# One decoder layer on eight cores: feature-major products with 32-column weights, index scores in row halves, a ninth weight place, memory units spread further

## The chip, the cores and the metric

The kernel runs on the 8 cores of one Trainium2 chip, two dies of four cores. Each core computes 64 of the 512 tokens (with a halo of two) and streams all the weights from HBM for itself; the cores exchange nothing. The metric is the device time in microseconds (us) of the slowest core.

## What is computed

One decoder layer for 512 tokens of width 2048, in float32, cut to what matters here:

```
u = rms_norm(x)
q, k, v, qi, ki, wi, s, ga, gb = split(u @ w_in)        # 1024, 256, 256, 1024, 64, 16, 512, 2048, 2048 columns
dots = einsum('qhd,sd->qhs', qi, ki)                    # 16 index heads of 64
idx  = einsum('qh,qhs->qs', wi, relu(dots))             # top-128 keys of each query are kept
y_a  = attention(q, k, v, kept keys, position bias)     # 8 heads of 128, 2 key/value heads
y_b  = s5(s): scan over 32 groups of 64 states, gelu, g * sigmoid(g @ w_glu + b_glu)
x   += (sigmoid(ga) * (y_a @ w_a) + sigmoid(gb) * (y_b @ w_b)) @ w_out
x   += cross_attention(rms_norm(x), k and v from rms_norm(mem) @ w_kv)     # mem: 256 rows
x   += conv_ffn(rms_norm(x))                            # up 2 x 5632, width-3 convolution, silu, down
out = rms_norm(x)
```

## The kernel before

The weights are one stream of 257 units (`STREAM`, L109 on), each of up to 2048 columns by 128 rows, 1 MB. SyncE loads them in a fixed order (`ORDER`, `LOADS`), each into a place (`SLOT`); a load waits until the unit that used the place before is done on TensorE (`units_done`). There are 7 ring places, and further ones that open when an area comes free: one in `x_area` from the `gb` units on, later three in `late` and `keys_area`, five in `s5_area`, two more in `x_area`: 18 in all. TensorE takes the units in stream order, and small jobs of other parts of the layer are put by hand between them.

The stages, in order of time: the `s` units (full products of all 512 tokens); eight rounds of one `keys` unit and two `q` units; eight rounds of one `values` unit and two `ga` units, with the index scores between them (`idx`, `ga_jobs`); 16 `gb` units with mask, logits, softmax and weighing between them; then `memory_unit`s (`m`, 16 in all: keys and values of the cross-attention) among `wa` (8), `glu`, `wb` (4) and `wo` (16); then `cq`, `co`, `up` (88 units) and `down` (44).

`q`, `ga`, `gb`, `wa` and `wb` are feature-major: `feature_unit` (L425) takes the weights as the stationary operand and the core's 66 tokens (`WIN`) as the moving one. A unit of these has 16 blocks of 128 columns; each block is written as two products of 64 columns, into the halves of a bank. There are 16 + 16 + 16 + 8 + 4 = 60 such units. A float32 product stands in the trace as two weight loads and two matmuls, so one unit is 64 matmuls and 64 weight loads. `cq`, `wo`, `co`, `up` and `down` are token-major (`run`): stationary operands of 32 tokens, in four column groups of the array.

`dots` (L508) makes the index scores of one set of 32 tokens and four heads: for that, `qi` holds each head of 64 rows in a tile of 128 rows whose other half was set to zero, and `kit` holds the 64 key rows twice. ScalarE takes the relu of each result (`score_dots`), VectorE weighs and adds.

The `s`, `keys`, `values` and `m` weights are split into a high and a low part in place: ScalarE writes the high one (`split_high`), VectorE the low one (`split_low`, and `split_memory` for `m`), and TensorE makes three products of them. ScalarE's and VectorE's order of work around the `gb`, `m`, `wa` and `wb` units is written out by hand, one call after the other. In that order, four `m` units stand ahead of the first `wa` unit (`M_FIRST`), with `weigh(5)`, `s5_out(2)` and the two halves of `s5_drive` 3 between them:

```python
            memory_unit(0)
            weigh(5)()
            memory_unit(1)
            s5_out(2)()
            memory_unit(2)
            s5_drive_half(3, 0)
            memory_unit(3)
            s5_drive_half(3, 1)
```

Of the kernel before, what the change touches and what calls it, by code (L numbers as in the profile page):

```python
# [31 lines left out]
P = 128  # L32
D = 2048
T = 512
KD = D // P
# [3 lines left out]
IH, ID = 16, 64  # L39
# [20 lines left out]
G = 4  # L60
# [48 lines left out]
M_FIRST, M_LAST = 4, 3  # L109
# [26 lines left out]
S5_SLOTS, LATE_SLOTS, MEM_SLOTS = 5, 3, 2  # L136
X_SLOT = RING
FIRST_S5 = X_SLOT + 1
# [5 lines left out]
def open_slots(u):  # L144

    ring = list(range(RING))
    if u < END["gb"]:
        return ring + [X_SLOT] if u >= END["values"] + RING else ring
    if STREAM[u][0] == "m":
        return ring  # L150
    late = list(range(FIRST_LATE, FIRST_MEM)) if u >= AT["wa"] + RING + 1 else []
    s5 = list(range(FIRST_S5, FIRST_LATE)) if u >= AT["glu"] + RING + 1 + LATE_SLOTS else []
    mem = list(range(FIRST_MEM, SLOTS)) if u >= END["m"] + FIRST_MEM else []
    return late + s5 + mem + ring + ([X_SLOT] if u < AT["up"] + KD else [])
# [17 lines left out]
def layer(nc, wstream, xt, memt, params, xrows, gfinal, b_re, b_im, c_re, c_im, rel, onehot, strips, out):  # L172
    ctx = ExitStack()
    with ctx:
# [57 lines left out]
        qt, qi = carve(queries, [SETS, HEADS, S], [IH, WIN])  # L232
# [5 lines left out]
                 + [x_area[:, mem_places:mem_places + WIDE]] + [s5_area[:, i * WIDE:(i + 1) * WIDE] for i in range(S5_SLOTS)]  # L238
# [25 lines left out]
        prob_t = qi[:, :, :].rearrange("p h t -> p (h t)")[:, 0:2 * T].rearrange("p (b c) -> p b c", b=2)  # L264
# [97 lines left out]
        def _(pe):  # L362
# [145 lines left out]
            def dots(s, r):  # L508
# [137 lines left out]
            idx = [dots(s, r) for s in range(SETS) for r in range(G)]  # L646
# [14 lines left out]
            def ga_ready(j):  # L661
                if j == 0:
                    pe.wait_ge(sem("keys_kept"), 1 + KVH)
                else:
                    pe.wait_ge(sem(f"q_kept{j - 1}"), QUERY_MOVES[j - 1])

            ga_jobs = {0: [turn_wi, s5_past(2)], 1: idx[0:3], 2: idx[3:6], 3: idx[6:9], 4: idx[9:12], 5: [add_heads],
                       6: [s5_drive(1)], 7: [s5_turn(3)], 12: [s5_past(3)]}
            for k in range(KD):
                if k % 2 == 0:  # L670
                    values_unit(k // 2)
                feature_unit("ga", k, window_at, ga_bank, ga_ready)
                for job in ga_jobs.get(k, ()):
                    job()
# [65 lines left out]
            memory_unit(8)  # L740
            memory_unit(9)
# [5 lines left out]
            for k in range(SB):  # L747
                feature_unit("wb", k, lambda i: y[:, i, :], wb_bank, wb_ready)
                if k % 2 == 1:
                    memory_unit(10 + k // 2)  # L750
            memory_unit(12)


            def turned_rows(name, src, sem_name, count):
# [16 lines left out]
                side={1: [lambda: memory_unit(13)], 3: [lambda: memory_unit(14), mem_norms], 5: [lambda: memory_unit(15)]})  # L771
# [69 lines left out]
        def _(sp):  # L841
# [12 lines left out]
            for u in LOADS:  # L854
                if BEFORE[u] is not None:

                    sp.wait_ge(sem("units_done"), BEFORE[u] + 1)
                elif SLOT[u] == X_SLOT:

                    used(sp, "values")  # L860
                elif SLOT[u] == FIRST_S5:

                    sp.wait_ge(sem("gelu_done"), 1)
                elif SLOT[u] == FIRST_LATE:

# [5 lines left out]
                if u == UNITS["m"][QUARTER - 1] + RING + 1:  # L871
# [10 lines left out]
        def _(dve):  # L882
# [247 lines left out]
            step(nc.vector.memset(qi[:, :, :], 0.0))  # L1130
# [24 lines left out]
            for h in range(2):  # L1155
                r = slice(h * ID, (h + 1) * ID)
                nc.vector.tensor_copy(qi[r, h:HEADS:2, :], f[r, HEADS - PER_BANK:, :]).then_inc(sem("q_kept1"), 1)
# [162 lines left out]
            split_memory(2)  # L1320
            split_memory(3)
            memory(1)
            keep_y(2)
            split_memory(4)
            unturn(3)
            split_memory(5)
            scan(3)
            split_memory(6)
            turn_back(3)
            split_memory(7)  # L1330
            keep_y(3)
            gelu(0)
            memory(2)
            gelu(1)
            split_memory(8)
            split_memory(9)
# [10 lines left out]
            mult(y[:, :, :], gel[:, :, :], y_in[:, :, :]).then_inc(sem("glu_done"), 1)  # L1347
            split_memory(10)
            split_memory(11)
            memory(3)  # L1350
            split_memory(12)
# [7 lines left out]
            for k in range(13, KD):  # L1359
                split_memory(k)  # L1360
# [115 lines left out]
        def _(act):  # L1476
# [111 lines left out]
            for h in range(2):  # L1588
                r = slice(h * ID, (h + 1) * ID)
                copy(qi[r, HEADS + h:IH:2, :], f[r, :, :]).then_inc(sem("q_kept2"), 1)  # L1590

            def score_dots(n):
                b = filled(act, f"dots{n // G}{n % G}")
                if n >= 2:
# [3 lines left out]
            ga_turns = {0: [(s5_past, 2)], 1: [(score_dots, n) for n in range(3)], 2: [(score_dots, n) for n in range(3, 6)],  # L1598
                        3: [(score_dots, n) for n in range(6, 9)], 4: [(score_dots, n) for n in range(9, 12)],
# [75 lines left out]
            keep_prob(4)  # L1675
            keep_prob(5)
            memory(1)
# [3 lines left out]
            for k in range(3):  # L1681
                split_memory(k)
            act.dma_start(gfin, gfinal).then_inc(sem("gfin_in"), 16)
            split_memory(3)
            s5_drive(3)
            split_memory(4)
            memory(2)
            for k in range(5, 8):
                split_memory(k)
            gelu(0)  # L1690
            split_memory(8)
            split_memory(9)
# [5 lines left out]
            split_memory(10)  # L1698
            split_memory(11)
# [315 lines left out]

def columns(v):
    return np.asarray(v).reshape(-1, P).T
# [82 lines left out]
```

## Time and profile before

| what | value |
|---|---|
| median of 3 runs | 855.48 us (854.17 to 855.99) |
| the profiled execution | 851.74 us |
| its span, on core 6 | 849.9 us, mean granted TensorE clock 0.976 |
| spans of the other cores | 841.7 to 848.4 us |
| TensorE busy | 741.5 us, 87% of the span |
| DMA | 257.21 MB, 303 GB/s over the span |

The span runs from the first to the last instruction of a core, and the 1.8 us between it and the execution's time lie outside. PE is TensorE's matmuls, PEld its weight loads, which overlap them; DVE is VectorE, ACT ScalarE, POOL GpSimd. In rows of the timeline the columns are the start, the length, the engine, the line, the operation, out<-in, the stationary operand's rows*columns and the moving one's, the count, and in brackets the idle time before it with what ended it. "issue" there is idle time in which the engine waited for nothing that the profile shows.

### The profile page before, as it was taken

The page shows a single profiled execution, that of the slowest core. Times are in us where ns is not written, and L with a number is a line of the kernel's source. Part 1 is how long each engine was busy: PE and PEld are TensorE (multiplying, and loading weights), DVE is VectorE, ACT ScalarE, POOL GpSimd, SP SyncE. Part 2 cuts the span into 40 slices and gives each one's busy share as a digit, 9 for nine tenths or more (in the row PEclk, how much of TensorE's full clock was granted, in tenths as well). Part 3 has the DMA queues.
Part 4 walks back from the last instruction along what each step waited for, and adds up shares of the span by engine and source line. Part 5 has one row for each costly group of instructions (what it writes and reads, how often), then busy time and mean ns, then how long its engine had stood idle before and what let it go on. Part 6 is the DMA issues. An engine that isn't in the chain of part 4 may idle for free.

```text
span 849.9 us, 19828 instructions; the slowest of 8 cores (841.7 to 849.9 us)
## 1 busy us (share of the span) xinstructions
PE 741.5 (87%) x9052; PEld 412.8 (49%) x9052; DVE 291.2 (34%) x486; ACT 143.0 (17%) x251; POOL 204.9 (24%) x300
## 2 busy tenths in 40 slices
PE   5999999999789789999948999999988897666674
PEld 4877888588668678953433333333222242111111
DVE  6973445576455656612212012122112042000001
ACT  6821212220142431310121010000000000000001
POOL 0987988833205000000000003031203031000000
PEclk9999999999899889999988999999999999999999
DMA  8948778469996549999999999999999999999994
GB/s 262 320 148 243 272 242 288 165 235 337 328 342 238 203 153 338 335 346 334 339 341 342 333 337 342 339 340 331 342 346 343 328 344 347 342 328 344 342 343 182
DMA packets 42116, 257.21 MB, mean 303 GB/s; under 512 B 4816, under 2 KB 4816, under 8 KB 14256
## 3 DMA queue, kind: packets, MB, share of 16 engines
q1 hardware_dynamic: 39888, 250.84, 86.3%
q10 hardware_dynamic: 2144, 5.10, 2.4%
q8 instruction: 71, 1.16, 0.6%
q14 instruction: 13, 0.11, 0.0%
HBM read 254.61 MB, written 1.18 MB: 301 GB/s over the span
## 4 chain that ended last, share of the span: by engine, by line
PE 58%; DMA 28%; POOL 6%; issue 3%; DVE 3%; ACT 2%; DVEq 0%; SPq 0%; ACTq 0%; POOLq 0%
PE bank L385 56%; DMA s_area<-wstream 12%; DMA ring<-wstream 8%; POOL s_area L1775 5%; DMA keys_area<-wstream 4%; DMA late<-wstream 4%; PE bank L422 1%; POOL s5p L1775 1%; DVE ring_parts L927 1%; ACT x_area_parts L1485 0%; DVE s5p L892 0%; ACT ring_parts L1485 0%; DVE score L1171 0%; DVE late_parts L987 0%; DVE s_area L892 0%
## 5 line engine op out<-in xcount | busy, mean ns | idle before, releaser
L1775 POOL TENSOR_TENSOR relu<-queries,par 128x1024 f32<-128x1024 f32 (+1 forms) x6 | 16.2, 2704 | 399.0 <-DVE queries L902 399.0
L1775 POOL TENSOR_TENSOR s_area<-s_area 128x512 f32<-128x512 f32 (+9 forms) x106 | 94.9, 896 | 38.6 <-ACT s_area L1485 30.8
L385 PE MATMUL bank<-ring,acc 128*32 128x512 f32 (+1 forms) x936 | 98.4, 561 | 6.5 <-DMA ring<-wstream 6.4
L385 PE MATMUL bank<-window,ring 128*64 128x66 f32 x2944 | 97.3, 226 | 7.3 <-issue 7.3
L385 PEld LDWEIGHTS bank<-window,ring 128*64 128x64 f32 x2944 | 91.3, 140 | 22.4 <-issue 21.1
L385 PE MATMUL bank<-x_area_parts,ring_parts 128*128 128x256 f32 (+1 forms) x352 | 82.7, 348 | 4.9 <-DVE ring_parts L927 4.9
L385 PE MATMUL bank<-ring_parts,x_area_parts 128*128 128x512 f32 x224 | 68.0, 410 | 10.1 <-DVE late_parts L987 10.1
L385 PE MATMUL bank<-s_area,acc 128*32 128x512 f32 (+1 forms) x648 | 68.1, 562 | 3.3 <-DMA s_area<-wstream 3.1
L927 DVE TENSOR_TENSOR ring_parts<-ring,ring_parts 128x1024 fp32r<-128x1024 f32 (+2 forms) x40 | 44.4, 1117 | 70.7 <-ACT ring_parts L1485 70.4
L385 PEld LDWEIGHTS bank<-x_area_parts,ring_parts 128*128 128x128 f32 x352 | 55.8, 197 | 18.1 <-DVE ring_parts L927 6.1
L385 PEld LDWEIGHTS bank<-ring,acc 128*32 128x32 f32 x936 | 29.3, 110 | 71.9 <-issue 51.4
L1437 DVE TENSOR_SCALAR late<-bank,small 128x512 f32<-128x512 f32 (+1 forms) x6 | 4.2, 707 | 166.6 <-PE bank L385 166.6
L898 DVE TENSOR_TENSOR s_rows<-s_rows,bank 128x512 f32<-128x512 f32 x8 | 5.5, 686 | 157.0 <-PE bank L385 156.9
L385 PE MATMUL bank<-ring,x_area 128*32 128x512 f32 x304 | 37.6, 612 | 20.4 <-DMA ring<-wstream 20.3
L385 PEld LDWEIGHTS bank<-ring_parts,x_area_parts 128*128 128x128 f32 x224 | 43.0, 199 | 19.0 <-issue 10.5
L1485 ACT ACTIVATE ring_parts<-ring 128x1024 fp32r<-128x1024 f32 (+2 forms) x40 | 35.9, 911 | 78.4 <-DMA ring<-wstream 78.4
L385 PEld LDWEIGHTS bank<-s_area,acc 128*32 128x32 f32 x648 | 20.3, 110 | 49.2 <-issue 37.7
L1485 ACT ACTIVATE late<-bank,small 128x512 f32<-128x512 f32 (+1 forms) x12 | 7.8, 652 | 172.1 <-PE bank L385 172.1
L385 PE MATMUL bank<-s_area,x_area 128*32 128x512 f32 x208 | 25.0, 598 | 12.7 <-DMA s_area<-wstream 12.7
L1716 ACT ACTIVATE queries<-s_rows 128x512 f32<-128x512 f32 x8 | 5.0, 631 | 167.2 <-DVE s_rows L898 166.8
L385 PEld LDWEIGHTS bank<-ring,x_area 128*32 128x32 f32 x304 | 8.2, 110 | 48.5 <-DMA ring<-wstream 35.1
L385 PE MATMUL bank<-late_parts,ring_parts 128*128 128x512 f32 x80 | 31.5, 394 | 0.0
(261 smaller groups left out, 916.3 us busy)
## 6 DMA issues: line engine op xcount, KB each, us to landing
ring<-wstream SPq DMA_DIRECT2D x114, 1024.0 KB, 25.5
s_area<-wstream SPq DMA_DIRECT2D x48, 1024.0 KB, 32.9
x_area<-wstream SPq DMA_DIRECT2D x23, 1024.0 KB, 32.2
late<-wstream SPq DMA_DIRECT2D x22, 1024.0 KB, 32.8
ring<-wstream SPq DMA_DIRECT2D x24, 512.0 KB, 12.7
keys_area<-wstream SPq DMA_DIRECT2D x10, 1024.0 KB, 33.0
late<-xt SPq DMA_DIRECT2D x16, 256.0 KB, 15.2
ring<-wstream SPq DMA_DIRECT2D x8, 336.0 KB, 9.5
```

The source lines that it names most:

```text
L385: return nc.tensor.matmul(out_, lhs, rhs, start=start, stop=stop)
L422: ins = nc.tensor.transpose(b[:, i * P:(i + 1) * P], src[:, i * P:(i + 1) * P], ident)
L898: return nc.vector.tensor_tensor(out_, a, b, ALU.add)
L927: nc.vector.tensor_tensor(low(u, n), slots[SLOT[u]][:, 0:n], high(u, n).bitcast(F32), ALU.subtract).then_inc(sem("w_lo"), 1)
L1437: nc.vector.tensor_scalar(rows[:, 1, 0:w], banks[1][:, 0:w], small[:, 93:94], None, ALU.mult).then_inc(sem("up_rows1"), 1)
L1485: return nc.scalar.activation(out_, in_, ACT.Copy, scale=scale)
L1716: nc.scalar.activation(squares, res[:, s, :], ACT.Square, accum_out=small[:, 64 + s:65 + s]).then_inc(sem("row_squares"), 1)
L1775: return nc.gpsimd.tensor_tensor(out_, a, b, op)
```

## The change

- `feature_unit` makes four products of 32 columns (`QUARTER_P`) of each block of 128 in place of two of 64.
- `dots` makes two groups of four heads in one job: `qi` now holds two heads in a tile, one in rows 0 to 63 and one in rows 64 to 127, without zeros, and a product reads one half of the rows and writes one of two banks. 12 jobs become 6, with as many products. The heads are numbered anew (`index_head`), `qi` is copied in one piece and not set to zero first.
- The last 2048 columns of `late` are a place of their own (`TAIL_SLOT`) from the `gb` units on; the later places of `late` and `keys_area` are two in place of three, so there are still 18 in all.
- Two `m` units (`M_FIRST`) stand ahead of the first `wa` unit and not four; the others move back by up to two places, the last to the tenth `wo` unit. The halves of `s5_drive` 3 go behind the first two `wa` units. ScalarE's and VectorE's calls are put in an order to match.

```diff
-HALF_P = P // 2
+QUARTER_P = P // 4
-QUERY_MOVES = (2, 4, 2)
+QUERY_MOVES = (2, 3, 1)
-M_FIRST, M_LAST = 4, 3
+M_FIRST, M_LAST = 2, 5
-S5_SLOTS, LATE_SLOTS, MEM_SLOTS = 5, 3, 2
+S5_SLOTS, LATE_SLOTS, MEM_SLOTS = 5, 2, 2
+TAIL_SLOT = X_SLOT + 1
...
-        return ring + [X_SLOT] if u >= END["values"] + RING else ring
+        return ring + [X_SLOT, TAIL_SLOT] if u >= END["values"] + RING else ring
...
-        qt, qi = carve(queries, [SETS, HEADS, S], [IH, WIN])
+        qt, qi = carve(queries, [SETS, HEADS, S], [IH // 2, WIN])
...
-                        for h in range(2):
-                            c = b * P + h * HALF_P
-                            ins = mm(banks[j][h * HALF_P:(h + 1) * HALF_P, at:at + WIN], w[:, c:c + HALF_P], rhs(k),
+                        for h in range(4):
+                            c = b * P + h * QUARTER_P
+                            ins = mm(banks[j][h * QUARTER_P:(h + 1) * QUARTER_P, at:at + WIN], w[:, c:c + QUARTER_P], rhs(k),
...
-                    b = fill(f"dots{s}{r}")
+                    b = [fill(f"dots{s}{2 * pair + h}") for h in range(2)]
                     for g in range(G):
-                        ins = mm(b[S * g:S * (g + 1), :], qi[:, r * G + g, START[s]:START[s] + S], kit[:, :], True, True)
-                    ended(ins, f"dots{s}{r}")
+                        for h in range(2):
+                            r = slice(h * ID, (h + 1) * ID)
+                            ins = mm(b[h][S * g:S * (g + 1), :], qi[r, pair * G + g, START[s]:START[s] + S], kit[r, :], True, True)
...
-            ga_jobs = {0: [turn_wi, s5_past(2)], 1: idx[0:3], 2: idx[3:6], 3: idx[6:9], 4: idx[9:12], 5: [add_heads],
+            ga_jobs = {0: [turn_wi, s5_past(2)], 1: [idx[0]], 2: [idx[2]], 3: [idx[3]], 4: [idx[5]], 5: [add_heads],
+            values_jobs = {1: [idx[1]], 2: [idx[4]]}
...
             memory_unit(1)
             s5_out(2)()
-            memory_unit(2)
-            s5_drive_half(3, 0)
-            memory_unit(3)
-            s5_drive_half(3, 1)
...
+                if k in (0, 1):
+                    s5_drive_half(3, k)
...
-            memory_unit(8)
-            memory_unit(9)
+            memory_unit(6)
+            memory_unit(7)
...
-                side={1: [lambda: memory_unit(13)], 3: [lambda: memory_unit(14), mem_norms], 5: [lambda: memory_unit(15)]})
+                side={1: [lambda: memory_unit(11)], 3: [lambda: memory_unit(12)], 5: [lambda: memory_unit(13)],
+                      7: [lambda: memory_unit(14), mem_norms], 9: [lambda: memory_unit(15)]})
...
-            step(nc.vector.memset(qi[:, :, :], 0.0))
...
 (VectorE)
             shift(5)
+            unturn(2)
             normalise(3)
-            unturn(2)
+            split_memory(0)
             normalise(4)
-            split_memory(0)
+            split_memory(1)
             scan(2)
-            split_memory(1)
             normalise(5)
             turn_back(2)
+            keep_y(2)
+            memory(1)
             split_memory(2)
...
 (ScalarE)
             keep_prob(4)
+            split_memory(0)
             keep_prob(5)
-            memory(1)
+            split_memory(1)
             for j in range(len(PARTS)):
                 set_used(act, "gb", j)
                 nc.scalar.activation(part(sig_b, j), features_of(gb_bank, j), ACT.Sigmoid).then_inc(sem("gate_b_done"), 1)
-            for k in range(3):
-                split_memory(k)
...
+def index_head(r, g):
+    return 2 * (r // 2 * G + g) + r % 2
```

## Rows read from the trace of the kernel before

**Rows 1.** By stage: length, PE, PEld, DVE, ACT, POOL busy, PEclk, DMA, GB/s
```profile
63.50:138.70 75.20, 73.44 (x1252) 64.36 (x1251) 36.97 (x48) 13.69 (x24) 62.90 (x109) 1.00 0.79 256
138.70:215.60 76.90, 75.84 (x1311) 58.02 (x1313) 46.03 (x82) 17.77 (x31) 44.85 (x71) 1.00 0.73 256
215.60:278.50 62.90, 55.49 (x1138) 45.80 (x1135) 32.08 (x77) 16.31 (x33) 14.28 (x34) 0.95 0.90 304
278.50:308.30 29.80, 21.83 (x113) 18.74 (x114) 16.11 (x32) 7.93 (x12) 0.00 (x0) 0.77 0.38 141
308.30:359.00 50.70, 50.12 (x951) 46.04 (x951) 32.61 (x52) 16.97 (x26) 0.00 (x0) 1.00 0.95 314
359.00:468.00 109.00, 95.14 (x1090) 47.12 (x1090) 24.01 (x48) 15.18 (x31) 0.00 (x0) 0.94 0.99 341
602.00:842.20 240.20, 181.91 (x1740) 49.67 (x1732) 23.75 (x26) 6.02 (x11) 20.36 (x9) 0.99 0.98 336
```

**Rows 2.** Timeline of TensorE: two `q` units in the eight rounds of the q stage
```profile
105.89 3.96 PE L385 MATMUL bank<-window,ring 128*64 128x66 f32 x128
```

**Rows 3.** Groups by line and shape: weight loads of 64 and 32 columns
```profile
L385 PEld LDWEIGHTS bank<-window,ring 128*64 128x64 f32 x2944 | 91.3, 140 | 22.4 <-issue 21.1
L385 PEld LDWEIGHTS bank<-ring,acc 128*32 128x32 f32 x936 | 29.3, 110 | 71.9 <-issue 51.4 <-DMA ring<-wstream 16.8 <-ACT late L1485 1.2
```

**Rows 4.** What TensorE waited for: total, times, longest
```profile
PE bank L385 <- issue: 14.5, 9, 4.6
```

**Rows 5.** Timeline of TensorE in the gb stage: rows at its stalls
```profile
214.60 3.96 PE L385 MATMUL bank<-window,ring 128*64 128x66 f32 x128 [1.06 <-issue]
223.18 1.80 PE L385 MATMUL bank<-window,ring 128*64 128x66 f32 x26 [4.62 <-issue]
...
253.01 0.34 PE L385 MATMUL bank<-window,ring 128*64 128x66 f32 x4 [1.01 <-issue]
...
259.95 0.80 PE L385 MATMUL bank<-window,ring 128*64 128x66 f32 x19 [0.56 <-issue]
```

**Rows 6.** Timeline of TensorE in the cq stage, 32-column weights
```profile
422.12 2.83 PE L385 MATMUL bank<-s_area,late 128*32 128x128 f32 x96
...
427.32 2.70 PE L385 MATMUL bank<-ring,late 128*32 128x128 f32 x89 [2.17 <-issue]
429.76 0.29 PE L385 MATMUL bank<-s_area,late 128*32 128x128 f32 x3
429.86 0.27 PE L385 MATMUL bank<-ring,late 128*32 128x128 f32 x1
429.87 1.16 PE L385 MATMUL bank<-s_area,late 128*32 128x128 f32 x35
434.62 3.25 PE L385 MATMUL bank<-s_area,late 128*32 128x128 f32 x58 [3.59 <-issue]
```

**Rows 7.** The page: all instructions, and the first instruction queue (packets, MB, share)
```profile
span 849.9 us, 19828 instructions; the slowest of 8 cores (841.7 to 849.9 us)
...
q8 instruction: 71, 1.16, 0.6%
```

**Rows 8.** DMA queues in the stretch 89.6 to 94.1 us: instruction packets
```profile
q8 instruction: 2, 0.03, 3.3%
```

**Rows 9.** As rows 1, in the stretches behind two of the stalls
```profile
223.18:224.98 1.80, 1.80 (x28) 1.68 (x28) 0.00 (x0) 0.00 (x0) 0.00 (x0) 0.50 1.06 407
434.62:437.87 3.25, 3.25 (x58) 2.78 (x58) 0.11 (x1) 0.37 (x1) 0.00 (x0) 0.58 1.01 330
```

**Rows 10.** Timeline of TensorE around the first m units
```profile
284.41 2.93 PE L385 MATMUL bank<-x_area_parts,ring_parts 128*128 128x256 f32 x12 [4.88 <-DVE ring_parts L927]
...
290.93 1.63 PE L385 MATMUL bank<-x_area_parts,ring_parts 128*128 128x256 f32 x12
...
301.15 2.07 PE L385 MATMUL bank<-s_in,s_area 32*128 32x128 f32 x8 [2.64 <-DVE y L898]
```

**Rows 11.** Timeline of TensorE: the index scores of three jobs, after `ga` unit 1
```profile
147.88 2.94 PE L385 MATMUL bank<-kit,queries 128*32 128x512 f32 x24
```

More of the change, by code:

```diff
@@ L147, in open_slots @@
     if u < END["gb"]:
-        return ring + [X_SLOT] if u >= END["values"] + RING else ring
+        return ring + [X_SLOT, TAIL_SLOT] if u >= END["values"] + RING else ring
     if STREAM[u][0] == "m":
         return ring
-    late = list(range(FIRST_LATE, FIRST_MEM)) if u >= AT["wa"] + RING + 1 else []
-    s5 = list(range(FIRST_S5, FIRST_LATE)) if u >= AT["glu"] + RING + 1 + LATE_SLOTS else []
+    late = list(range(FIRST_LATE, FIRST_MEM)) if u >= AT["wa"] + RING + 2 else []
+    s5 = list(range(FIRST_S5, FIRST_LATE)) if u >= AT["glu"] + RING + 2 + LATE_SLOTS else []
     mem = list(range(FIRST_MEM, SLOTS)) if u >= END["m"] + FIRST_MEM else []
-    return late + s5 + mem + ring + ([X_SLOT] if u < AT["up"] + KD else [])
+    return late + s5 + mem + ring + [TAIL_SLOT] + ([X_SLOT] if u < AT["up"] + KD else [])
 M_AHEAD = 2.5
@@ L237, in layer @@
         slots = ([ring[:, i, :] for i in range(RING)]
-                 + [x_area[:, mem_places:mem_places + WIDE]] + [s5_area[:, i * WIDE:(i + 1) * WIDE] for i in range(S5_SLOTS)]
+                 + [x_area[:, mem_places:mem_places + WIDE]] + [late[:, KD * T - WIDE:]] + [s5_area[:, i * WIDE:(i + 1) * WIDE] for i in range(S5_SLOTS)]
                  + [late[:, more + i * WIDE:more + (i + 1) * WIDE] for i in range(LATE_SLOTS - 1)] + [keys_area[:, 0:WIDE]]
@@ L505, in s5_out, with dots @@
                 return job
-            def dots(s, r):
+            def dots(s, pair):
                 def job():
@@ L644, in turn_values @@
                     turn(f"values{j}", values[:, j * T:(j + 1) * T], QT)
-            idx = [dots(s, r) for s in range(SETS) for r in range(G)]
+            idx = [dots(s, pair) for s in range(SETS) for pair in range(G // 2)]
             def q_ready(j):
@@ L671, in _ @@
                     values_unit(k // 2)
+                    for job in values_jobs.get(k // 2, ()):
+                        job()
                 feature_unit("ga", k, window_at, ga_bank, ga_ready)
@@ L749, in _ @@
                 if k % 2 == 1:
-                    memory_unit(10 + k // 2)
-            memory_unit(12)
+                    memory_unit(8 + k // 2)
+            memory_unit(10)
             def turned_rows(name, src, sem_name, count):
@@ L1154, in _ @@
                 nc.vector.tensor_copy(dst, src).then_inc(sem("q_kept1"), 1)
-            for h in range(2):
-                r = slice(h * ID, (h + 1) * ID)
-                nc.vector.tensor_copy(qi[r, h:HEADS:2, :], f[r, HEADS - PER_BANK:, :]).then_inc(sem("q_kept1"), 1)
+            nc.vector.tensor_copy(qi[:, 0:G, :], f[:, HEADS - PER_BANK:, :]).then_inc(sem("q_kept1"), 1)
             split_low(UNITS["values"][1])
@@ L1311, in _ @@
             shift(5)
+            unturn(2)
             normalise(3)
-            unturn(2)
+            split_memory(0)
             normalise(4)
-            split_memory(0)
+            split_memory(1)
             scan(2)
-            split_memory(1)
             normalise(5)
             turn_back(2)
+            keep_y(2)
+            memory(1)
             split_memory(2)
+            unturn(3)
             split_memory(3)
-            memory(1)
-            keep_y(2)
+            scan(3)
+            turn_back(3)
             split_memory(4)
[L1325 to L1330, printed above, removed]
             keep_y(3)
             gelu(0)
+            split_memory(5)
+            gelu(1)
             memory(2)
-            gelu(1)
-            split_memory(8)
-            split_memory(9)
+            split_memory(6)
+            split_memory(7)
             for j in range(len(PARTS)):
@@ L1347, in _ @@
             mult(y[:, :, :], gel[:, :, :], y_in[:, :, :]).then_inc(sem("glu_done"), 1)
+            split_memory(8)
+            split_memory(9)
             split_memory(10)
-            split_memory(11)
-            memory(3)
-            split_memory(12)
             dve.wait_ge(sem("a_gated"), len(PARTS))
@@ L1358, in _ @@
                 plus(part(sig_b, j), part(sig_a, j), part(sig_b, j)).then_inc(sem("merged"), 1)
-            for k in range(13, KD):
+            split_memory(11)
+            memory(3)
+            for k in range(12, KD):
                 split_memory(k)
@@ L1587, in _ @@
             f = features_of(q_bank, 2)
-            for h in range(2):
-                r = slice(h * ID, (h + 1) * ID)
-                copy(qi[r, HEADS + h:IH:2, :], f[r, :, :]).then_inc(sem("q_kept2"), 1)
+            copy(qi[:, G:2 * G, :], f[:, :, :]).then_inc(sem("q_kept2"), 1)
             def score_dots(n):
@@ L1596, in score_dots @@
                 read(nc.scalar.activation(relu[:, n % 2, :], b[:, :], ACT.Relu), f"dots{n // G}{n % G}")
-            ga_turns = {0: [(s5_past, 2)], 1: [(score_dots, n) for n in range(3)], 2: [(score_dots, n) for n in range(3, 6)],
-                        3: [(score_dots, n) for n in range(6, 9)], 4: [(score_dots, n) for n in range(9, 12)],
+            ga_turns = {0: [(s5_past, 2)], 1: [(score_dots, n) for n in range(4)], 2: [(score_dots, n) for n in range(4, 6)],
+                        3: [(score_dots, n) for n in range(6, 10)], 4: [(score_dots, n) for n in range(10, 12)],
                         6: [(s5_drive, 1)], 7: [(s5_tables, 3)], 12: [(s5_past, 3)]}
@@ L1675, in _ @@
             keep_prob(4)
+            split_memory(0)
             keep_prob(5)
-            memory(1)
+            split_memory(1)
             for j in range(len(PARTS)):
@@ L1680, in _ @@
                 nc.scalar.activation(part(sig_b, j), features_of(gb_bank, j), ACT.Sigmoid).then_inc(sem("gate_b_done"), 1)
-            for k in range(3):
-                split_memory(k)
             act.dma_start(gfin, gfinal).then_inc(sem("gfin_in"), 16)
+            memory(1)
+            split_memory(2)
+            s5_drive(3)
             split_memory(3)
-            s5_drive(3)
             split_memory(4)
+            split_memory(5)
+            gelu(0)
             memory(2)
[L1688 to L1692, printed above, removed]
+            split_memory(6)
+            split_memory(7)
             used(act, "glu")
@@ L1697, in _ @@
                                      bias=col("b_glu", j)).then_inc(sem("glu_sig"), 1)
-            split_memory(10)
-            split_memory(11)
+            for k in range(8, 12):
+                split_memory(k)
             memory(3)
@@ L2061 @@
         for r in range(G):
-            pick[ID + r * G + g, g, r] = 1.0
+            pick[ID + index_head(r, g), g, r] = 1.0
     fixed = {
```

8 lines of the change are left out of this document (5 added, 3 removed).

## The prediction

> **What bounds the kernel now.** I read the stages first [rows 1]: busy time, count of instructions, granted clock and DMA rate of each. From 308 us on the DMA engines are 95 to 99% taken and move 314 to 341 GB/s; from 602 us TensorE works 181.9 of 240.2 us and waits for weights. That part is bound by bytes, and the change moves none. Ahead of it, from 63 to 308 us, the DMA share is 0.38 to 0.90; TensorE is busy for 73.4 of 75.2, 75.8 of 76.9 and 55.5 of 62.9 us, then for 21.8 of 29.8: here TensorE sets when places come free, so when the transfers start. A microsecond that the front loses moves the whole saturated part with it; nothing later can win it back except by transfers that run further ahead.
>
> The second view is what TensorE waited for. Nine waits, 14.5 us, are put down to "issue", the longest 4.6 us [rows 4]: waits for nothing that the program wrote. The timeline shows where they lie [rows 5]: in the middle of a unit, where no semaphore is asked. Between the restart at 214.60 and the stall before 223.18 stand exactly 128 matmuls, so with their weight loads 256 instructions. In the cq stage it is again 89 + 3 + 1 + 35 = 128 from 427.32 to the stall that ends at 434.62 [rows 6]. The page closes it [rows 7]: the first instruction queue moved 71 packets and 1.16 MB, 16 KB each, and 71 x 256 = 18176 is TensorE's share of the 19828 instructions. So TensorE's code comes in blocks of 256 instructions, and in these nine places a block came late.
>
> From restart to restart one block cost 8.58 us (214.60 to 223.18), 6.94 (253.01 to 259.95) and 7.30 (427.32 to 434.62) [rows 5, 6]. Run without a stall, 256 instructions of the feature products take 3.96 us [rows 2]. Had two blocks been on their way together, the stall of 4.62 us could not have followed straight on the one of 1.06; I conclude that one block is fetched while one is run, and that a block costs the longer of its run and its fetch.
>
> The Trainium skill's "Advanced Engine Details and Errata", section "ISA Cache", states cache lines of 16 KB, 256 instructions, and only two of them; the trace agrees with its 256 to 256. The same section gives TensorE 128 KB, which would be eight lines; the stalls one block apart speak against that here.
>
> **The change, part by part.**
>
> *32-column products.* A unit's columns times tokens stay the same, in four column groups and not two. In cq, 32-column products with 128 moving columns start every 2.83/96 = 29.5 ns or less [rows 6]; 66 columns would be 15.2 ns by that, and 128 of them 1.95 us per unit at most, against 3.96/2 = 1.98 now [rows 2]. A weight load falls from 140 to 110 ns but there are twice as many [rows 3]. By the array alone the unit gains 0 to 0.2 us; I take 0.1, 60 units 6 us, and it counts only where code is not late.
>
> The instructions double: 60 units x 128 more = 7680, 30 blocks. A unit is then 256 instructions, one whole block, run in under 2 us. What does a fetch cost where the DMA engines are not full? Upper end: 6.9 to 8.6 us, as at the stalls, where the gb and cq stages have a DMA share of 0.90 to 0.99 [rows 1]. Lower end: two packets came within 4.5 us (89.6 to 94.1 us) in a stretch without stalls [rows 8]; closer ones I found nowhere from 60 to 365 us. With one 1 MB unit per block of 5 us the engines would move some 210 GB/s, a share of 0.6, between the two; packets of the q and ga stages came 75.2/9.8 = 7.7 us apart on average without stalling, which bounds nothing from below. I take 5.4 us and keep 4.3 and 8.6.
>
> Blocks now (PE + PEld counts, divided by 256) and after, with the stage's time at 5.4 us a block [rows 1]:
> - q: 2503, 9.8 blocks; 17.8 after; 96.1 us against 75.2: +20.9.
> - ga: 2624, 10.3; 18.3; 98.6 against 76.9: +21.7.
> - gb: 2273, 8.9; 16.9; 91.3 against 62.9: +28.4.
> - wa to wb: 1902, 7.4; 13.4 (12 units); 72.4 against 50.7: +21.7.
> Sum +92.7 us, and 6.6 us for each 0.1 us of the price (66.4 blocks).
>
> *Clock.* Behind the stalls of 4.62 and 3.59 us the granted clock stood at 0.50 and 0.58, so at 1.2 GHz, where it had been 2.4 [rows 9]; behind 2.17 us the 89 matmuls of cq took 30 ns each, as before [rows 6]. A block of 2 us that is fetched in 5.4 leaves an idle 3.4 us, so the clock would fall at times. That costs nothing in a feature unit, which has the time, but doubles long products: 8 keys units, 8 values and some 13 m units of about 3 us would add up to 90 us. I take 12 and keep 0 to 90.
>
> *Memory units moved.* Ahead of the first wa unit TensorE stalls 4.88 us for the split of the first m unit's weights and 2.64 us for VectorE's y, and runs cold behind both: 2.93 us for 12 products that take 1.63 otherwise [rows 10], three half units so. ScalarE now splits the first two units before the gate's sigmoids, and the halves of s5_drive wait behind wa units. 4.88 + 2.64 + 3 x 1.3 = 11.4: I take 11 of gain, between 0 (the wait goes to the softmax's last head, which the wa units need) and 20 (the 30 us stage has only 21.8 of TensorE's work). VectorE (16 of 30 us) and ScalarE (8) have room [rows 1].
>
> *Index scores.* 24 records take 2.94 us [rows 11], four groups of three jobs 11.8. With two row halves at work together half of it goes, 5.9 us, if ScalarE empties two banks as fast. Where the stage goes at the pace of code, as forecast, it is worth nothing: 0, kept to -5.9. The zeroing and the extra copies that fall away are VectorE's and ScalarE's, busy 37 of 75 and 14 of 75 us there: nothing.
>
> *Ninth place.* One 1 MB transfer earlier, 3.1 us at 340 GB/s, once, where places bound; when code bounds, they do not: 0, kept to -3.1. SyncE's waits move by one unit with it.
>
> *Lead.* A slower front lets the queue fill all 18 places before wo. That can give back at most the 58 us that TensorE waits from 602 on [rows 1]; the number of places is 18 as before: I take 8, between 0 and 40.
>
> Sum, on the profiled execution's 851.7: + 92.7 + 12 - 11 - 8 = 937. The median of the runs is 3.7 above that execution, so 940.
>
> **The rivals.**
> - *Fetch at its cheapest.* At 4.5 us a block, clock kept: 92.7 - 59.8 = 32.9, less 19: 866, with the median's 3.7 about 870. The two close packets speak for it, the lower DMA rate too; against it, that they stand alone.
> - *Fetch at the saturated price, or the clock down.* At 7.3 us: 92.7 + 126 + 12 - 19 = 1063. Against it: at that pace the DMA engines are half idle, and then a packet waits less.
> - *Faster: code keeps up.* If TensorE's fetch can run several blocks ahead when it is asked to, or costs under 4.1 us in a half-idle queue, the stalls do not come. Then 60 units x 0.1, 5.9 of the scores, 11 of the m units and 3.1 of the place: 851.7 - 26 = 826, and 815 if also the present stalls fall away. It decides at about 4.3 us a block, where the sum is 851.7 + 19.6 - 19 = 852, no change. For it: no packet interval shows a floor, since the kernel seldom asks for more. Against it: two stalls one block apart.
> - The 128 KB that the Trainium skill's "Advanced Engine Details and Errata", section "ISA Cache", gives TensorE would be this rival's ground, eight blocks and not two; the same section's two lines would be the forecast's.
> - *The change of the instruction count isn't there*: excluded, each product is written out once by `mm`.
>
> **How the numbers follow.** Chances: the forecast, 4.6 to 6.4 us a block, 0.74 (876, with the clock kept, to 1007 by the sum and the median's 3.7); the cheapest fetch down to no change 0.06; the saturated price or cold clock 0.08; faster 0.12. A measurement of this kernel tells about 0.2% (1.7 us) from nothing. Slower by more 0.86, within it 0.02, faster 0.12. The range is 858 to 1008: it takes in the forecast's 876 to 1007 and most of the cheapest fetch, and leaves out the faster cases and the saturated price, 2 in 10.
>
> **What would show it.** The first instruction queue: about 101 packets. TensorE's waits put down to "issue": over 80 us and not 14.5, each in a unit of feature products, restarts about 128 matmuls apart and 4.6 to 6.4 us from each other. The q, ga and gb stages at about 200 GB/s, gb ending near 350 us, wb near 440. A feature unit without a stall at 1.8 to 2.0 us. No stall of 4.9 us ahead of the first m unit. The prediction is wrong if the blocks come less than 4.3 us apart; it is wrong in its reason if the units themselves take 3 us or more without an idle gap, since then the array and not the code sets the pace.

## The result, and the profile after

The changed kernel took 947.61 us (median of four runs, 945.47 to 977.63) against 855.63 us before: a ratio of 1.107, 95% interval 1.1042 to 1.1098. The forecast was slower, at 940 us within 858 to 1008. Here and below the ratios leave out executions in which the cores of one die ran at a lower granted clock, as one of the four did here; the medians and the spread are over all. The profiled execution took 948.58 us, its span is 946.8 us.

The page of the changed kernel, all instructions and the first instruction queue, which answer to [rows 7]:

```profile
span 946.8 us, 27496 instructions; the slowest of 8 cores (925.7 to 946.8 us)
...
q8 instruction: 101, 1.65, 0.7%
```

What its TensorE waited for with nothing named, answering to [rows 4]:

```profile
PE bank L386 <- issue: 101.0, 42, 6.2
```

71 packets have become 101, and 14.5 us of waits without a cause in the program have become 101.0. Its stages, answering to [rows 1]: q, ga, gb, then from the first memory unit to the memory unit behind the last `wb`:

```profile
63.70:169.20 105.50, 82.98 (x2275) 71.24 (x2275) 30.95 (x46) 13.84 (x24) 67.42 (x121) 0.90 0.57 185
169.20:278.00 108.80, 80.35 (x2340) 64.36 (x2343) 47.64 (x86) 16.89 (x30) 38.40 (x63) 0.90 0.59 202
278.00:364.90 86.90, 65.30 (x2162) 52.63 (x2153) 33.94 (x74) 17.74 (x32) 11.79 (x30) 0.82 0.61 214
364.90:470.10 105.20, 78.20 (x1835) 69.76 (x1838) 49.82 (x86) 24.46 (x40) 0.00 (x0) 0.85 0.72 251
```

Three things are to be seen. The stages are longer by 30.3, 31.9 and 24.0 us in q, ga and gb. TensorE is busy for only 83 of 105.5 us in q, where it was 73.4 of 75.2. And the granted clock, 1.00 in q and ga before, is 0.82 to 0.90 in these four stretches, so busy time itself has grown. The DMA engines, the bound of the later stages, stand at 0.57 to 0.61 in q, ga and gb and wait for places (SyncE waits for TensorE in 272.8 us of the 302 from 63 to 365).

The timeline of TensorE in gb (start, length, operation, [idle before, releaser]) shows where the waits lie, answering to [rows 5]:

```profile
277.08 3.74 PE L386 MATMUL bank<-window,ring 128*32 128x66 f32 x128 [6.21 <-issue]
283.92 3.75 PE L386 MATMUL bank<-window,ring 128*32 128x66 f32 x128 [3.10 <-issue]
290.94 0.89 PE L386 MATMUL bank<-window,ring 128*32 128x66 f32 x23 [3.27 <-issue]
```

From restart to restart 128 products, 256 instructions, 6.84 and 7.02 us. The products themselves take 3.75 us here, at 1.2 GHz (granted clock 0.50 from 283.92 to 290.94 us), behind idle gaps of 6.21 and 3.10 us, and 2.05 us where no wait stands ahead of them:

```profile
95.99 2.05 PE L386 MATMUL bank<-window,ring 128*32 128x66 f32 x128
```

So the 32-column products by themselves are hardly slower (1.98 us a unit before). Between the end of work at 270.87 and the restart at 277.08 the first instruction queue moved one packet. From 60 to 490 us TensorE has 42 gaps of over 0.3 us; 39 of them end 1.22 to 1.53 us after the end of a packet of that queue, and 17 times the next restart follows 253 to 257 recorded instructions later. That ties the waits to code.

In q the stalls stand mostly two blocks apart (511, 509, 765, 512, 510 and 512 instructions between these restarts):

```profile
72.08 0.66 PE L386 MATMUL bank<-window,ring 128*32 128x66 f32 x14 [3.98 <-issue]
88.80 1.37 PE L386 MATMUL bank<-window,ring 128*32 128x66 f32 x41 [5.19 <-issue]
102.78 1.46 PE L386 MATMUL bank<-window,ring 128*32 128x66 f32 x84 [1.97 <-issue]
118.16 0.39 PE L386 MATMUL bank<-x_area_parts,ring_parts 128*128 128x512 f32 x1 [2.61 <-issue]
131.02 0.51 PE L386 MATMUL bank<-window,ring 128*32 128x66 f32 x18 [3.39 <-issue]
144.36 1.00 PE L386 MATMUL bank<-window,ring 128*32 128x66 f32 x53 [1.71 <-issue]
155.88 1.73 PE L386 MATMUL bank<-window,ring 128*32 128x66 f32 x71 [3.35 <-issue]
```

A block that holds the long products of a keys unit runs longer than its successor's fetch and does not wait; the one after it, full of short products, does. The long block's spare time is not carried over: the block that starts at 72.08 runs for some 9.4 us, and from 72.08 to 81.5 us the queue moved one packet and no second, though the DMA engines stood idle in the last 2 us of it. It moved one as well in the long blocks from 88.80 and from 131.02.

The first memory unit, answering to [rows 10], now starts without an idle gap, and the products of both of the first two run at 1.62 us:

```profile
365.76 1.62 PE L386 MATMUL bank<-x_area_parts,ring_parts 128*128 128x256 f32 x12
...
374.40 1.21 PE L386 MATMUL bank<-s_area 128*32 128x66 f32 x13 [2.00 <-DVE s_area L1123]
```

The 4.88 us stall is gone; a new one of 2.00 us, for VectorE's last step of the turned states, stands ahead of the first `wa`.

### The profile page after: what moved, and what is told of

It is laid out like the page before. It is cut to its first block, busy times and chain, and to the rows that moved or that the text cites. A ratio compares the mean times of both kernels' runs of the same rounds, so it can differ in the third digit from the quotient of the medians.

```text
span 946.8 us, 27496 instructions; the slowest of 8 cores (925.7 to 946.8 us)
## 1 busy us (share of the span) xinstructions
PE 765.6 (81%) x12892; PEld 438.4 (46%) x12892; DVE 287.0 (30%) x484; ACT 142.4 (15%) x250; POOL 200.6 (21%) x300
## 4 chain that ended last, share of the span: by engine, by line
PE 38%; DMA 17%; issue 4%; DVE 1%; ACT 0%; DVEq 0%; ACTq 0%; SPq 0%
PE bank L386 37%; DMA s_area<-wstream 10%; DMA ring<-wstream 7%; PE bank L423 0%; DVE late L898 0%; DVE s_rows L904 0%; ACT L1484 0%; DVE queries L1418 0%; DVE late L1474 0%; ACT queries L1716 0%; DVE acc L898 0%; DVE small L1407 0%; ACT acc L1729 0%; DVEq L175 0%; DVE queries L908 0%
## 5 line engine op out<-in xcount | busy, mean ns | idle before, releaser
L386 PE MATMUL bank<-window,ring 128*32 128x66 f32 x5632 | 106.5, 236 | 58.1 <-issue 58.1
L386 PEld LDWEIGHTS bank<-window,ring 128*32 128x32 f32 x5632 | 96.0, 120 | 75.1 <-issue 74.2
L1775 POOL TENSOR_TENSOR s_area<-s_area 128x512 f32<-128x512 f32 (+9 forms) x106 | 91.2, 860 | 93.5 <-ACT s_area L1487 85.9
L386 PE MATMUL bank<-ring,acc 128*32 128x512 f32 (+1 forms) x984 | 101.7, 551 | 2.5 <-DMA ring<-wstream 2.1
L386 PE MATMUL bank<-x_area_parts,ring_parts 128*128 128x256 f32 (+1 forms) x352 | 89.8, 371 | 3.5 <-issue 3.5
L386 PEld LDWEIGHTS bank<-x_area_parts,ring_parts 128*128 128x128 f32 x352 | 61.6, 216 | 17.4 <-issue 7.8
L933 DVE TENSOR_TENSOR ring_parts<-ring,ring_parts 128x1024 fp32r<-128x1024 f32 (+2 forms) x40 | 43.8, 1109 | 80.8 <-ACT ring_parts L1487 80.6
L386 PE MATMUL bank<-ring,x_area 128*32 128x512 f32 x272 | 32.7, 598 | 22.5 <-DMA ring<-wstream 22.5
L386 PEld LDWEIGHTS bank<-s_area,acc 128*32 128x32 f32 x648 | 20.9, 110 | 43.9 <-issue 41.4
L386 PE MATMUL bank<-late_parts,ring_parts 128*128 128x512 f32 x80 | 34.3, 429 | 0.0
L1487 ACT ACTIVATE s_area<-bank 128x512 f32<-128x512 f32 (+1 forms) x26 | 14.4, 564 | 123.6 <-PE bank L386 92.0
L386 PE MATMUL bank<-x_area,acc 128*32 128x512 f32 x264 | 29.4, 592 | 0.0
```

Source lines behind the costliest of these rows:

```text
L933: nc.vector.tensor_tensor(low(u, n), slots[SLOT[u]][:, 0:n], high(u, n).bitcast(F32), ALU.subtract).then_inc(sem("w_lo"), 1)
L1487: return nc.scalar.activation(out_, in_, ACT.Copy, scale=scale)
L1775: return nc.gpsimd.tensor_tensor(out_, a, b, op)
```

## The experiments

Theory C: TensorE's code comes in blocks of 256 instructions, one fetched while one runs, and 30 more of them come late. Its rivals: the 32-column products or the clock are what costs (A); the rest of the change carries part of it (R); the load of the weight transfers alone makes the code late (L).

**e1, quarters alone.**

```
-HALF_P = P // 2
+QUARTER_P = P // 4
...
-                        for h in range(2):
+                        for h in range(4):
```

> The kernel before, with the feature-major products alone put in quarters of 32 columns; memory units, index scores and weight places stay as before. Theory C (code): the loss comes from TensorE's 7680 more instructions, 30 more blocks of 256 that are each fetched while one block is run; the rest of the change gives back what the change's page shows, the 4.9 us stall ahead of the first memory unit. Then this kernel is slower than the changed one: 950 to 975 us, 101 packets on the first instruction queue, some 100 us of waits put down to issue. Theory R (rest): the order of the memory units or the pairs of row halves carry part of the loss; then this kernel is faster than the changed one, 900 to 940 us.

Measured: 962.52 us, ratio 1.12 (1.1128 to 1.1273); 101 packets; issue waits 98.6 us. So the quarters alone carry the whole loss and the rest of the change gives something back; R falls.

**e2, the rest alone.** The changed kernel with `HALF_P` and its loop of two put back.

> The changed kernel, with the feature-major products back at halves of 64 columns: spread memory units, ninth place and index scores in row halves alone. Theory C (code): TensorE's code is 19 to 20 thousand instructions again, some 71 packets, issue waits near 14.5 us, and the rest of the change is worth what the page of the changed kernel shows ahead of the first memory unit: 835 to 850 us, faster than the kernel before. Theory R (rest): 865 us or more, since part of the 92 us stays.

Measured: 840.9 us (lowest 836.08), ratio 0.9829 (0.979 to 0.9869): faster than both kernels. The page:

```profile
span 834.3 us, 19816 instructions; the slowest of 8 cores (827.4 to 834.3 us)
...
q8 instruction: 71, 1.16, 0.5%
```

What TensorE waited for:

```profile
PE bank L386 <- issue: 10.9, 6, 4.0
```

Back at 71 packets the waits are 10.9 us. From gb's end to the end of `wo` it took 128.2 us against 137.6 before, 9.4 less; ga took 71.45 against 76.9.

**e3, code without products.** In the 64-column loop of the kernel before:

```
                             c = b * P + h * HALF_P
+                            for _ in range(9):
+                                pe.wait_ge(sem("ones_set"), 1)
```

Nine such waits, which share instructions two by two and with the product, are four more instructions per product.

> The kernel before, its 64-column products untouched, with 128 more TensorE instructions in each of the 60 feature units that wait for a semaphore which was set at the very start (satisfied at once). The computation is whole. Theory C (code): a unit takes 256 instructions of code as in the changed kernel, so the blocks come late in the same way: 930 to 985 us, 101 packets on the first instruction queue, and issue waits of 80 us or more with restarts 256 instructions apart, though each product is that of before. Theory A (array): the 32-column products are what costs (their loads, their clock); then waits that are met at once cost little: 855 to 880 us, feature units at 2 to 2.6 us.

Measured: 1542.28 us, ratio 1.8086: both theories miss. As a test it failed, because a wait that is met at once is not cheap. The timeline of TensorE, and what it waited for:

```profile
103.76 22.73 PE L385 MATMUL bank<-window,ring 128*64 128x66 f32 x98 [0.15 <-issue]
```

```profile
PE bank L385 <- issue: 25.4, 104, 3.9
```

98 recorded products (two to a written one, so 49) take 22.73 us: 0.46 us each instead of 0.06, with the granted clock at 0.51, about 0.1 us for each of the four added instructions. One thing it does show: the page has 101 packets again, and at more than 10 us a block the code is hardly ever late (104 waits of 0.24 us on average). The count alone does not stall; the count in too short a time does.

**e4, quarters in gb alone.**

```
+                        n = 4 if name in ('gb',) else 2
+                        for h in range(n):
```

> The kernel before, with quarters of 32 columns in the 16 units of gb alone: 2048 more instructions, 8 blocks. Theory C (code), by the changed kernel's gb stage (86.9 us against 62.9): gb takes 20 to 32 us longer and the end gives little of it back: 870 to 887 us, 79 packets, 30 to 45 us of issue waits. Theory A (array): the unit itself takes longer than 2.0 us without a gap. If a place-bound lead hides it: 856 to 862 us.

Measured: 875.82 us, ratio 1.0271 (1.024 to 1.0302), 79 packets, 26.6 us of issue waits, which is short of the 30 to 45 expected. The stage:

```profile
213.32:298.75 85.43, 62.60 (x2163) 50.24 (x2163) 33.62 (x78) 18.88 (x37) 16.27 (x36) 0.88 0.72 239
```

85.4 against 62.9 us: 22.5 longer, and the end by about as much (2.71% of 854 is 23). The loss follows the stage in which the instructions stand.

**e10, quarters in q alone**, made as e4 was.

> The kernel before with quarters of 32 columns in the 16 units of q alone: 2048 more instructions, 8 blocks, 79 packets. By my sum's way (blocks of a stage times 5.4 us) q takes 20.9 us longer: 870 to 878 us, as in e4. If a block costs the longer of its own run and its fetch, one by one, the long products of the keys units between the q units (up to 6 us) lend no time to the short blocks, and q takes the 30 to 36 us longer that the changed kernel and e1 show: 880 to 892 us.

Measured: 888.11 and 892.1 us in the two executions that count for a ratio, 1.044 of the 852.75 before (the median of all four is 898.51). That is the second way's 880 to 892 us, at its upper end. q and ga on the slowest core of the first of them:

```profile
64.37:170.44 106.07, 88.40 (x2275) 77.08 (x2275) 31.43 (x47) 13.88 (x24) 67.77 (x118) 0.80 0.58 187
170.44:255.79 85.35, 85.07 (x1310) 65.25 (x1312) 44.16 (x82) 17.79 (x31) 34.84 (x57) 0.85 0.64 222
```

q is 30.9 us longer, of which 17.7 are issue waits; TensorE's busy time there grew by 15.0 us, at a granted clock of 0.80. And ga, whose code is that of before, takes 8.5 us more, busy throughout at 0.85. That part isn't shown to come from the change: only this core and core 0 have it, and on the six others ga takes 77.1 to 78.4 us, where it took 75.3 to 76.9 before. On core 2, from 63.32 to 162.90 us at a granted clock of 0.93, q takes 99.6 us, with 19.0 of issue waits and 80.6 of busy time. The spans of those six cores, 871.1 to 884.9 us, fit either way, so the stage has to decide: on the eight cores q takes 99.6 to 112.4 us, on every one more than the 96.1 of my sum's way, if not always the 105 to 111 of the second.

**e5, the transfers made light.** On top of e1:

```
+                m = n // 4 if STREAM[u][0] in ("q", "ga", "gb", "wa", "wb") else n
...
-                            c = b * P + h * QUARTER_P
+                            c = (b * P + h * QUARTER_P) % (WIDE // 4)
```

> The kernel with quarters alone (e1), but each of the 60 units of q, ga, gb, wa and wb brings only its first 512 of 2048 columns, and its products read those columns four times over; the rest of the weights is left out, the count of instructions is that of e1. It asks what a block of TensorE's code costs when the weight transfers leave the DMA engines free. In the traces so far two restarts one block apart stood 4.8 us from each other where the DMA share was under 0.1, and 5.8 to 7.8 us where it was over 0.9. Theory F (a fetch has a floor of its own): the one-block restarts all lie at 4.5 to 5.2 us, the issue waits stay at 50 us or more, 900 to 945 us. Theory L (the transfers' load alone makes the code late): issue waits under 25 us, 800 to 860 us.

Measured: 887.88 us, ratio 1.0444 (1.0383 to 1.0506); issue waits 51.6 us. Stages q, ga and gb, and restarts in gb from the timeline:

```profile
64.90:149.66 84.76, 77.05 (x2276) 66.90 (x2275) 33.19 (x48) 13.89 (x25) 64.31 (x113) 0.96 0.36 94
149.66:234.78 85.12, 76.18 (x2340) 58.20 (x2344) 48.80 (x86) 17.82 (x31) 42.68 (x66) 0.98 0.31 98
234.78:302.22 67.44, 56.15 (x2160) 45.24 (x2152) 29.33 (x73) 17.32 (x34) 12.07 (x30) 0.97 0.34 100
```

```profile
237.83 2.43 PE L385 MATMUL bank<-window,ring 128*32 128x66 f32 x128 [0.35 <-issue]
241.56 0.65 PE L385 MATMUL bank<-window,ring 128*32 128x66 f32 x26 [1.30 <-issue]
245.48 0.67 PE L385 MATMUL bank<-window,ring 128*32 128x66 f32 x31 [0.66 <-issue]
249.57 0.74 PE L385 MATMUL bank<-window,ring 128*32 128x66 f32 x34 [0.87 <-issue]
```

The time lies between the two ranges, and both theories are half right. A block now costs 3.73, 3.92 and 4.09 us here (3.55 to 4.47 in the six one-block restarts with a DMA share under 0.3), less than the 4.5 to 5.2 that F expected. In the changed kernel 17 such intervals average 6.2 us, and the eight with a share over 0.9 lie between 5.8 and 7.9. So the weight transfers account for up to some 2 of 6 us. They don't always: in e1, with all the weights, 18 such intervals between 60 and 490 us average 5.1 us, and five of them take 3.73 to 3.92 at a DMA share of 0.36 to 0.75. But with most of that load gone the kernel is still 4.4% slower than the one before: L falls as well. Two intervals of the changed kernel, 4.82 and 4.83 us in a stretch where the DMA engines were idle, do not fit a floor of 3.7; that stays open.

**e8, as many instructions in another shape.** In the kernel before:

```
+                        for t in range(2):
+                            a, z = t * WIN // 2, (t + 1) * WIN // 2
...
+                                ins = mm(banks[j][h * HALF_P:(h + 1) * HALF_P, at + a:at + z], w[:, c:c + HALF_P], rhs(k)[:, a:z],
```

> The kernel before with its 64-column products, each split into two of 33 tokens: as many instructions as in quarters (e1), no product of 32 columns. The computation is whole. Theory C (code): the count alone decides, so issue waits of 40 us or more stand in the feature units, and each of them ends just after a packet of the first instruction queue; 940 to 990 us, as the unit's own run, by twice the weight loads, is 2 to 3.9 us of a block that costs 4.8 or more. Theory A (the 32-column form is what stalls): no more issue waits than before (14.5 us); the time is then only what the second loads cost, 855 to 960 us.

Measured: 1004.43 us, ratio 1.1761 (1.1703 to 1.1818), 101 packets, issue waits 29.1 us in 16: twice those of before, but short of 40, and a time above both ranges. The ten of over 0.3 us from 60 to 520 us end 1.30 to 1.54 us after a packet of the first instruction queue. A unit in the timeline:

```profile
109.23 4.47 PE L385 MATMUL bank<-window,ring 128*64 128x33 f32 x128
```

At 4 us and more a unit, its 256 instructions take about as long as a fetch, so the array and not the code sets this kernel's pace. It neither supports nor refutes C by its total; it shows that the 32-column form isn't needed for such stalls, and that a block which runs for over 4 us mostly hides the next.

**e6 and e7, fewer instructions.** The feature products of e2 in whole blocks of 128 columns, everywhere (e6) and in gb alone (e7):

```
-                        for h in range(2):
...
+                        at128 = b * P
+                        ins = mm(banks[j][:, at:at + WIN], w[:, at128:at128 + P], rhs(k),
```

> The changed kernel with the feature products in whole blocks of 128 columns: 64 instructions per feature unit, 3840 fewer than with halves, 56 packets. Theory C (code): issue waits fall from 10.9 us (e2) to under 4. What TensorE's array makes of it the trace of before doesn't show: if a unit stays at 2.0 us, 830 to 838 us; if the loads of 128 columns can't hide beside products of 66 tokens and a unit takes 2.6 to 3 us, q and ga go to TensorE's pace and the time is 850 to 890 us.

> e2 with whole blocks of 128 columns in gb alone, the one front stage where halves still wait for code (units there take 3.9 us on average, 2.0 of it products). Theory C (code): the issue waits of gb fall away, gb ends 5 to 10 us earlier, 830 to 838 us. If another wait of gb (VectorE, places) takes their place: 838 to 845 us, as e2. If the wide products are slower than 3 us a unit: 845 to 860 us.

Measured: e6 917.02 us, ratio 1.0764 (1.0723 to 1.0804); e7 850.23 us, ratio 0.9976 (0.9959 to 0.9993). A unit in e6's timeline, and e7's gb stage:

```profile
103.04 3.68 PE L386 MATMUL bank<-window,ring 128*128 128x66 f32 x32
```

```profile
210.00:293.55 83.55, 83.22 (x629) 77.62 (x629) 34.47 (x79) 18.73 (x35) 16.00 (x36) 0.90 0.75 255
```

e6 is slower than the 890 us that I had allowed; e7 lies in the range for slow wide products. With 56 packets e6's issue waits are 3.7 us, as the code says, and e7's gb has none. But a unit of whole blocks takes 3.68 us, and in gb TensorE is busy for 83.2 of 83.6 us where e2 took 66.2. The array takes more than the code gives back; halves stay the best of the three widths.

**e9, the index scores alone.** From the change:

```
+                        for h in range(2):
+                            r = slice(h * ID, (h + 1) * ID)
+                            ins = mm(b[h][S * g:S * (g + 1), :], qi[r, pair * G + g, START[s]:START[s] + S], kit[r, :], True, True)
```

> The kernel before with the index scores in row halves alone (64-column products, order of the memory units and eight places as before). My sum put them at 0, kept to -5.9 us, because I saw the ga stage at the pace of code. In e2, where code keeps up, ga took 71.5 us against 76.9 before, 5.4 less. If the saving in ga reaches the end: 847 to 851 us against 854, and the order of the memory units with the ninth place is worth the other 8 or so of e2's 13 us. If the gb stage eats it (in e2 gb took 66.2 against 62.9): 852 to 856.

Measured: 850.07 us against 852.91, ratio 0.9958 (0.9941 to 0.9975): 3.6 us, the saving of ga in the main. e2's ratio is worth 14.6 us of 854, so by difference the order of the memory units with the ninth place is worth some 11. The ninth place wasn't tried by itself.

## Why the prediction was right

The sign, the size and the mechanism held. On the profiled execution the sum said 851.7 + 85.7; the run took 96.8 more, its span 96.9. The median's 3.7 us on top of the profiled execution didn't recur: the run after is 1 us above its median.

**Instruction blocks.** 101 packets, restarts 256 instructions apart, a unit of 2.05 us without a wait: near the forecast, which had 1.8 to 2.0 us for the unit and 4.6 to 6.4 us from restart to restart. Of the 17 intervals nine lie in that range and seven above it. What the sum called a stage's growth by blocks, and the issue waits added there: q 20.9 and 22.5; ga 21.7 and 27.4; gb 28.4 and 12.4; from gb's end to the last `wb` 21.7 and 24.4. These sums, 92.7 and 86.7, are not the same quantity, since a stage's length holds busy time too: q, ga and gb grew by 30.3, 31.9 and 24.0 us, where the sum had 71.0 together. gb's blocks wait partly where TensorE idled before (55.5 of 62.9 us busy [rows 1]), and in ga a block is mostly dearer than 5.4 (5.4 to 7.1 us in its five one-block intervals). So gb ended at 364.9 us and not near 350.

**How blocks add up.** I multiplied a stage's blocks by a price and took the longer of that and the stage. e5 shows where this fails: at 3.55 to 4.47 us a block q would need at most 17.8 x 4.47 = 80 us, by the middle of it 71, no more than before; it took 84.8, and ga 85.1. A long block lends its spare time to none. So the point at which code decides, 4.3 us by my sum, is lower in this kernel, and the rival "code keeps up" has less ground than its 0.12: even at some 4 us e5 is 4.4% slower, more than the 1.7% that the rest of the change gives (e2).

**Clock.** The 12 us were a price for long products alone, and it was nearly right. Against e2, which differs in the width alone, TensorE's busy time from the start of q to the end of `wo` grew by 38.1 us (326.3 to 364.4): some 14 in the long products of the keys, values and m units, some 20 in feature units and 6 in short jobs. Feature units behind a stall pay too (3.75 us for 2.05). The prediction put that at nothing, as the unit has the time, and the rows of gb bear it out: after 3.74 and 3.75 us of products a wait of 3.10 and of 3.27 us still follows. How much of the 20 us lengthened other blocks, no run shows.

**Memory units.** Forecast -11; e2 saves 9.4 us from gb's end to the end of `wo` (some 11 by the difference of e2 and e9), and the wait of 4.88 us is gone. The 2.00 us for VectorE ahead of the first `wa` came instead of the 2.64 for its y.

**Index scores and ninth place.** Forecast nothing in a stage at the pace of code. ga took 108.8 us on the slowest core of the changed kernel and 108.8 on that of e1, without the new scores: nothing there. Over the eight cores it is 102.4 to 109.3 and 107.2 to 112.5, but q, whose TensorE work is the same in both, differs as much, so a gain of some 3 us stays open. Where code keeps up they save 5.4 us in ga (e2) and 3.6 at the end (e9).

**Lead.** The end of `wo` came 111.6 us later (416.1 to 527.7), the end of the span 96.9: 14.7 us given back where the sum had 8. Of the 111.6, with 9.4 gained by the memory units and 13.8 lost in long products, 107.2 are left for blocks and short jobs, where the sum had 92.7: about 5.6 us for each of its 66.4 blocks and not 5.4. Together: blocks +14.5, clock +1.8, memory units +1.6, lead -6.7, which makes the 11.2 us between 85.7 and 96.9. That the median came out within 8 us of the forecast is partly luck: too little for blocks stood against too little lead and the 3.7 us that didn't recur.

**The rivals.** The price of the cheapest fetch (4.5 us) is real, but not the rule: eight of ten one-block intervals of e5, with light transfers, lie below it, and with all the weights some come near it or under it (4.55 us in the changed kernel, 3.73 in e1). The two close packets did not stand alone either: two more start 4.5 us apart at 263.65 us, in the trace of before. The saturated price is real too, where the DMA share is over 0.9; the front is there only in part of the time.

The Trainium skill's "Runtime: NRT & Kernel Launch", section "Instruction fetch mechanics", has the next block fetched while the current one is executed, which the trace bears out; it adds that crossing into a new block is mostly hidden. It gives TensorE memory for 2048 instructions, which would be eight blocks, and a few lines on speaks of two in all. Here 101 us of waits at such crossings were not hidden, and with eight blocks held a long block's spare time would not be lost; the measurement decides, and speaks for two.

## What to carry to other kernels

Count the instructions that an engine gets through per microsecond before splitting its products: where TensorE runs 256 of them in less than some 4 to 6 us (3.6 to 7.9 here from restart to restart), the code comes late. Look for it in waits that name nothing, in the packets of the instruction queue just ahead of the restarts, and stage by stage, since a long block doesn't save for a short one. And a change of several parts can hide its gain: the rest of this one, with halves kept, is 1.7% faster than before.

## What the runs showed that was not expected

The time of a feature unit goes by the columns of weights loaded, not by the moving tokens: 64 products with 64 columns take 1.98 us (31 ns each [rows 2]), 128 with 32 columns 2.05 us (16 ns), 128 with 64 columns and half the tokens 4.47 us (35 ns), 32 with 128 columns 3.68 us (115 ns). I read it so: two groups of 64 columns work side by side, four of 32 give no more than that, and a whole block has nothing beside it. No run tells this from a limit on how fast products follow each other. The Trainium skill's "TensorE: Matmul & The Clock Gate", section "LDWEIGHTS (loading the stationary operand)", puts a load at its columns divided by 1.2, in ns: 107 for 128 columns, near the 115 of e6. For 64 columns it gives 53, and two such loads at once would be 27 a product, an estimate from the page: the 31 and 35 measured lie 4 and 8 ns above it.

On TensorE an instruction that only makes two waits, both already met, cost about 0.1 us (e3, at a granted clock of 0.51), as much as three 64-column products.
